# Gated delta net in an encoder layer: the output norm's squares, gate product and root product change engines, and two small steps of the recurrence are rewritten

### What is the reference?

```python
def _gated_delta_chunked(q, k, v, g, beta):
    ...
    lower = jnp.where(strict, jnp.einsum('bhnid,bhnjd->bhnij', kb, k) * decay, 0.0)
    tmat = lower + jnp.eye(c, dtype=jnp.float32)
    ...
    sol = lax.linalg.triangular_solve(tmat, rhs, left_side=True, lower=True, unit_diagonal=True)
    ...
    def step(state, inp):
        qg_i, kg_i, u_i, w_i, qk_i, gl_i = inp
        v_new = u_i - jnp.einsum('bhck,bhkv->bhcv', w_i, state)
        o_i = jnp.einsum('bhck,bhkv->bhcv', qg_i, state) + jnp.einsum('bhij,bhjv->bhiv', qk_i, v_new)
        state = state * gl_i[..., None, None] + jnp.einsum('bhck,bhcv->bhkv', kg_i, v_new)
        return state, o_i
...
    o = (o_fwd + o_bwd).transpose(0, 2, 1, 3)
    o = o * lax.rsqrt(jnp.mean(o * o, axis=-1, keepdims=True) + EPS) * g_out.astype(jnp.float32)
    o = o * jax.nn.silu(gate.astype(jnp.float32).reshape(b, s, DN_HEADS, DN_HEAD_V))
```

### What does the change do?

- ScalarE (r = 14, second half) no longer copies bank 6 to `of`; it writes the squares of bank 6 to `oq`.
- VectorE (r = 15) multiplies bank 6 by the gate into `og` and only then signals that the bank is free (`s_o`); then it sums the squares. Its product by the root at r = 17 is gone.
- GpSimd (r = 15) no longer makes the squares and the gate product; at r = 17 it makes the product by the root (`oy`).
- The two scalings at r = 5 (keys, queries) by GpSimd become one instruction over both.
- The first mask product of the solve (r = 3) by VectorE reads PSUM bank `bz(n)`, and waits for the matmul that puts `Mb` there, where it read `Mb` in SBUF.

```diff
@@ ScalarE, r == 14, s_ >= 8
                     m = n - 16
                     if m:
-                        act.wait_ge(o_g, m)
-                    act.copy(out=of, in_=bank(6)).then_inc(s_o, 1)
+                        act.wait_ge(o_ms, m)
+                    act.activation(out=oq, in_=bank(6), func=AF.Square).then_inc(o_sq, 1)
@@ VectorE
             elif r == 3:
-                dve.wait_ge(e_m, n + 1)
+                dve.wait_ge(l_z, upto(LZ, n, 3))
...
-                dve.tensor_tensor(out=joined(Vb[:, 7 * d_, :, :], d_, 0), in0=joined(Mb[n % 2], d_, 0), in1=..., op=ALU.mult).then_inc(l_v, 1)
+                dve.tensor_tensor(out=joined(Vb[:, 7 * d_, :, :], d_, 0), in0=joined(heads(bz(n)), d_, 0), in1=..., op=ALU.mult).then_inc(l_v, 1)
...
             elif r == 15 and s_ >= 8:
                 m = n - 16
                 dve.wait_ge(o_sq, m + 1)
-                if m >= 4:
-                    dve.wait_ge(o_y, m - 3)
+                if m:
+                    dve.wait_ge(o_y, m)
+                dve.tensor_tensor(out=og, in0=bank(6), in1=gate_s[:, t, :], op=ALU.mult).then_inc(s_o, 1)
                 dve.tensor_reduce(out=small[...], in_=heads(oq), axis=AX.X, op=ALU.add).then_inc(o_ms, 1)
-            elif r == 17 and s_ >= 8:
-                m = n - 16
-                dve.wait_ge(o_rs, m + 1)
-                dve.wait_ge(o_g, m + 1)
-                if m >= 2:
-                    dve.wait_ge(o_t, m - 1)
-                dve.tensor_tensor(out=oy[m % 2], in0=heads(og), in1=bc(small[...]), op=ALU.mult).then_inc(o_y, 1)
@@ GpSimd, r == 5
-                for a_ in range(2):
-                    ins = pool.tensor_tensor(out=kqg[n % 3][:, :, a_, :], in0=kqT[:, :, t, a_, :], in1=heads(eg[n % 2]), op=ALU.mult)
-                ins.then_inc(e_kq, 1)
+                pool.tensor_tensor(out=kqg[n % 3], in0=kqT[:, :, t, :, :], in1=bc(heads(eg[n % 2]).unsqueeze(2), [128, 4, 2, 128]), op=ALU.mult).then_inc(e_kq, 1)
@@ GpSimd
-            elif r == 15 and s_ >= 8:
+            elif r == 17 and s_ >= 8:
                 m = n - 16
+                pool.wait_ge(o_rs, m + 1)
                 pool.wait_ge(s_o, n + 1)
-                if m:
-                    pool.wait_ge(o_ms, m)
-                pool.tensor_tensor(out=oq, in0=of, in1=of, op=ALU.mult).then_inc(o_sq, 1)
-                if m:
-                    pool.wait_ge(o_y, m)
-                pool.tensor_tensor(out=og, in0=of, in1=gate_s[:, t, :], op=ALU.mult).then_inc(o_g, 1)
+                if m >= 2:
+                    pool.wait_ge(o_t, m - 1)
+                pool.tensor_tensor(out=oy[m % 2], in0=heads(og), in1=bc(small[...]), op=ALU.mult).then_inc(o_y, 1)
```

More of the change, by code:

```diff
@@ L266, in build_program @@
         Vn = [A.alloc("Vn%d" % i, [128, 4, 128], BF16) for i in range(2)]
-        of = A.alloc("of0", [128, 512], F32)
+        A.alloc("of0", [128, 512], F32)
         og = A.view("gbc", [128, 512], F32)
@@ L339, in build_program @@
         s_z, s_p1, s_y, s_p2, s_v, s_p3, s_s, s_po, s_o = (sem("s_" + k) for k in ("z", "p1", "y", "p2", "v", "p3", "s", "po", "o"))
-        o_sq, o_ms, o_ln, o_rs, o_g, o_y, o_t, o_e = (sem("o_" + k) for k in ("sq", "ms", "ln", "rs", "g", "y", "t", "e"))
+        o_sq, o_ms, o_ln, o_rs, o_y, o_t, o_e = (sem("o_" + k) for k in ("sq", "ms", "ln", "rs", "y", "t", "e"))
         ep_mm, ep_sq, ep_rs, ep_rc, ep_st, ep_ad = (sem("ep_" + k) for k in ("mm", "sq", "rs", "rc", "st", "ad"))
@@ L1468, in dve_dn @@
             beats(dve, dve_unit)
-            dve.wait_ge(o_y, 16)
+            dve.wait_ge(o_ms, 16)
             dve.sem_inc(ph["dve"], 1)
@@ L1491, in dve_unit @@
                     dve.wait_ge(s_z, 4)
-                dve.tensor_tensor(out=joined(Vb[:, 7 * d_, :, :], d_, 0), in0=joined(Mb[n % 2], d_, 0), in1=bc(joined(lmask(d_, 0), d_, 0).unsqueeze(1), [128, 4, 64, 1]), op=ALU.mult).then_inc(l_v, 1)
+                dve.tensor_tensor(out=joined(Vb[:, 7 * d_, :, :], d_, 0), in0=joined(heads(bz(n)), d_, 0), in1=bc(joined(lmask(d_, 0), d_, 0).unsqueeze(1), [128, 4, 64, 1]), op=ALU.mult).then_inc(l_v, 1)
             elif 4 <= r <= 9:
@@ L1509, in dve_unit @@
                 dve.wait_ge(o_sq, m + 1)
-                if m >= 4:
-                    dve.wait_ge(o_y, m - 3)
+                if m:
+                    dve.wait_ge(o_y, m)
+                dve.tensor_tensor(out=og, in0=bank(6), in1=gate_s[:, t, :], op=ALU.mult).then_inc(s_o, 1)
                 dve.tensor_reduce(out=small[:, 4 * (m % 4):4 * (m % 4) + 4], in_=heads(oq), axis=AX.X, op=ALU.add).then_inc(o_ms, 1)
-            elif r == 17 and s_ >= 8:
-                m = n - 16
-                dve.wait_ge(o_rs, m + 1)
-                dve.wait_ge(o_g, m + 1)
-                if m >= 2:
-                    dve.wait_ge(o_t, m - 1)
-                dve.tensor_tensor(out=oy[m % 2], in0=heads(og), in1=bc(small[:, 4 * (m % 4):4 * (m % 4) + 4].unsqueeze(2), [128, 4, 128]), op=ALU.mult).then_inc(o_y, 1)
         def gpsimd_program(pool):
@@ L1576, in gpsimd_program @@
             beats(pool, pool_unit)
-            pool.wait_ge(o_g, 16)
+            pool.wait_ge(o_y, 16)
             pool.sem_inc(ph["pool"], 1)
@@ L1654, in pool_unit @@
                 pool.tensor_tensor(out=gib[n % 2], in0=bc(identb.unsqueeze(1), [128, 4, 128]), in1=bc(gl[:, 4 * d_:4 * d_ + 4, t:t + 1], [128, 4, 128]), op=ALU.mult).then_inc(e_gi, 1)
-            elif r == 15 and s_ >= 8:
+            elif r == 17 and s_ >= 8:
                 m = n - 16
+                pool.wait_ge(o_rs, m + 1)
                 pool.wait_ge(s_o, n + 1)
-                if m:
-                    pool.wait_ge(o_ms, m)
-                pool.tensor_tensor(out=oq, in0=of, in1=of, op=ALU.mult).then_inc(o_sq, 1)
-                if m:
-                    pool.wait_ge(o_y, m)
-                pool.tensor_tensor(out=og, in0=of, in1=gate_s[:, t, :], op=ALU.mult).then_inc(o_g, 1)
+                if m >= 2:
+                    pool.wait_ge(o_t, m - 1)
+                pool.tensor_tensor(out=oy[m % 2], in0=heads(og), in1=bc(small[:, 4 * (m % 4):4 * (m % 4) + 4].unsqueeze(2), [128, 4, 128]), op=ALU.mult).then_inc(o_y, 1)
         def sync_program(sp):
```

### What does the profiler show before the change?

One profiled execution on the slowest core, in us unless ns is written; L12 is line 12 of the kernel. 1 busy time (PEld: TensorE's weight loads), 2 busy tenths in 40 slices (PEclk: granted clock), 3 DMA queues, 4 the chain that ended last, 5 costly groups with the idle time before them and its releaser, 6 DMA issues.

```text
span 1262.2 us, 23951 instructions; the slowest of 8 cores (1257.1 to 1262.2 us)
## 1 busy us (share of the span) xinstructions
PE 1147.4 (91%) x7959; PEld 616.5 (49%) x7959; DVE 635.1 (50%) x1039; ACT 614.6 (49%) x1264; POOL 485.0 (38%) x416
## 2 busy tenths in 40 slices
PE   2699899999799988886889999999999989999997
PEld 1245445455477777763434444434444434444443
DVE  4576565567488888882658996421121111212111
ACT  3466346665499988883557777721111111111111
POOL 0332325532588889994215552221102210000022
PEclk9899999999899999997999999999999999999999
DMA  8998253431200000009935958685741124442011
GB/s 177 152 172 139 30 100 57 81 78 35 51 2 3 3 3 2 3 2 204 188 72 113 177 95 121 100 147 104 133 69 49 67 51 83 68 83 51 17 50 67
DMA packets 103426, 101.00 MB, mean 80 GB/s; under 512 B 72296, under 2 KB 83828, under 8 KB 103308
## 3 DMA queue, kind: packets, MB, share of 16 engines
q0 software_dynamic: 22896, 45.13, 23.2%
q1 hardware_dynamic: 80412, 54.34, 18.6%
HBM read 112.91 MB, written 8.59 MB: 96 GB/s over the span
## 4 chain that ended last, share of the span: by engine, by line
PE 73%; ACT 6%; POOL 5%; issue 5%; DMA 5%; DVE 4%; POOLq 0%; SPq 0%; DVEq 0%; ACTq 0%
PE pb L734 21%; PE pb L746 12%; PE pb L887 7%; PE pb L777 4%; PE pb L761 4%; PE pb L795 4%; DMA arena<-arena 4%; PE pb L836 3%; PE pb L1050 2%; PE pb L948 2%; PE pb L963 2%; PE pb L1054 2%; POOL arena L1642 2%; PE pb L466 1%; DMA arena<-x 1%
## 5 line engine op out<-in xcount | busy, mean ns | idle before, releaser
L734 PE MATMUL pb<-arena 128*128 128x512 bf16 x1216 | 266.1, 382 | 5.9 <-DVE arena L654 3.5
L734 PEld LDWEIGHTS pb<-arena 128*128 128x128 bf16 x1216 | 119.7, 99 | 152.3 <-issue 11.2
L1390 DVE TENSOR_TENSOR arena<-pb,arena 128x512 bf16<-128x512 f32 x88 | 57.2, 686 | 226.5 <-ACT arena L1143 226.3
L1143 ACT ACTIVATE arena<-pb 128x512 bf16<-128x512 f32 x88 | 48.3, 595 | 219.8 <-PE pb L734 218.3
L746 PE MATMUL pb<-arena 128*128 128x512 bf16 x704 | 152.3, 379 | 0.0
L1258 ACT CAST arena<-pb 128x512 bf16<-128x512 f32 x224 | 124.4, 604 | 15.9 <-PE pb L1054 11.2
L1628 POOL DMA_DIRECT2D arena<-w_gu x40 | 21.5, 537 | 262.3 <-PE pb L734 203.2
L746 PEld LDWEIGHTS pb<-arena 128*128 128x128 bf16 x704 | 68.9, 98 | 83.1
L1050 PE MATMUL pb<-arena 128*128 128x128 bf16 x896 | 87.0, 220 | 22.9 <-DVE arena L1496 18.1
L687 POOL TENSOR_TENSOR arena<-arena 128x1024 f32<-128x1024 f32 x16 | 37.5, 2344 | 151.3 <-DVE arena L654 151.3
L1496 DVE TENSOR_TENSOR arena<-pb,arena 128x256 bf16<-128x256 f32 x192 | 78.7, 420 | 23.6 <-PE pb L1050 21.3
(11 more groups left out here) (215 smaller groups left out, 2221.1 us busy)
## 6 DMA issues: line engine op xcount, KB each, us to landing
arena<-w_gu POOLq DMA_DIRECT2D x44, 512.0 KB, 5.1
arena<-x SPq DMA_DIRECT2D x32, 512.0 KB, 6.4
out<-arena SPq DMA_DIRECT2D x16, 512.0 KB, 2.6
arena<-arena SPq DMA_DIRECT2D x24, 256.4 KB, 3.8
arena<-w_dn POOLq DMA_DIRECT2D x11, 512.0 KB, 7.8
arena<-w_inr POOLq DMA_DIRECT2D x4, 1024.0 KB, 15.1
arena<-w_ckv POOLq DMA_DIRECT2D x4, 1024.0 KB, 13.1
arena<-w_cqt POOLq DMA_DIRECT2D x1, 2048.0 KB, 30.4
```

The lines of the kernel that those rows point to most:

```text
L734: ins = pe.matmul(out=bank(B + 2 * a_ + nn), lhsT=w_[:, c, a_, :], rhs=h3T[:, c, CS[tg * 2 + nn]], start=c == 0, stop=c == 7)
L1390: dve.tensor_tensor(out=aT[(h // 2) % NFF][:, CS[h % 2]], in0=src, in1=sg[h % 2], op=ALU.mult).then_inc(f_at, 1)
```

### How long did it take before?

| | before |
|---|---|
| median of 3 runs | 1266.8 us |
| profiled execution, its own time | 1263.75 us |
| its span (slowest core) | 1262.2 us |
| mean granted TensorE clock of that core | 0.977 |
| busy PE / DVE / ACT / POOL | 1147.4 / 635.1 / 614.6 / 485.0 us |

### Faster or slower?

New time over old: 1.0241, so slower.

The changed kernel takes 1296.85 us (median of 4 runs, 1294.93 to 1302.09) against 1266.15 us before: 1.0241 times, 95% interval 1.0219 to 1.0264, or 30.7 us slower. Now and then one half of the chip runs an execution at a lower clock, whatever the kernel: the medians are over all executions, the ratios over the undisturbed ones alone.

The account below looks back on a forecast made before the run. The prediction took one loop through two TensorE waits to bound the delta net's second half: 10.9 us a unit instead of 8.2, about 13 units x 2.6 = 34 us more. It forecast 1300 us, range 1283 to 1316.

Parts of the forecast that it names:

- That GpSimd was the busiest engine and would be relieved, and that this would not decide: Delta net, second half: GpSimd, busy 32.46 of 33.00 us, loses work, but engine orders create two TensorE waits.
- The wait for bank 6: Second half, L1024: TensorE waits 1.3 to 1.8 us for VectorE's gate product, which stands behind the subtraction L1506.
- The wait of the transposes for the root product: Second half, L1110: transposes wait 1.4 to 1.5 us for GpSimd's root product, which stands behind the scaling.
- That both waits are on one loop: Second half: both TensorE waits lie on one loop, so a unit takes 10.9 us instead of 8.2.
- the five terms of the loop: L1024 to GpSimd's start 4.3, scaling 2.5, product 1.1, transposes and matmuls 1.6, subtraction and gate product 1.4 us.
- The other three (4.3, 1.1 and 1.4): Loop terms: L1024 to exponential's end and GpSimd's start 4.3, root product 1.1, subtraction and gate product 1.4 us.
- 13 units at 2.6 us, 34 us in all: Second half: about 13 of 16 units run with the longer loop before the pipeline drains, 13 x 2.6 = 34 us.
- GpSimd's work at 7.0 us a unit, VectorE's at 6.1: Second half, work per unit after the change: GpSimd falls to about 7.0 us, VectorE to about 6.1.
- That the first half and later stages hardly move, and that the clock might add some: Outside the second half hardly any change; more TensorE gaps could lower its clock there and add some us.
- The strongest way to the other side: Four units under way hide the waits: unit about 7.2 us, 13 us saved, 1253 us; faster by over 1% had 0.12.

### Why was the prediction right?

The main cause of the 30.7 us: the change put two products, which TensorE waits for, behind other work in the orders of VectorE and GpSimd. The first is the gate product, which frees a PSUM bank for the next unit; the second is the root product, which TensorE transposes. With only these two products moved one step earlier in the orders of the same engines, the changed kernel took 1266.32 us, 0.9999 times the kernel before. No instruction's own time explains any of the loss.

- *That GpSimd was the busiest engine and would be relieved, and that this would not decide.* GpSimd was busy for 32.68 of 33.01 us of the stage and is now busy for 25.24 of 44.16. With both products moved earlier it was busy for 24.95 of 32.99 us, and the kernel was still no faster than before. The Trainium skill (Perfetto Trace Analysis, section "Identifying the Most-Contended Engine") advises to improve the engine with the highest occupancy first; by that rule one would look for a gain. The traces show one only in part. The period stayed at 8.21 us, since TensorE's 7.2 us of work a unit and two waits for ScalarE's copies, 0.59 and 0.26 us, make up nearly as much. Where the pipeline drains the relief counts: with both products earlier the delta net took 257.9 to 261.6 us on the eight cores, 263.6 to 265.1 before. But the next stage opens with an array that a DMA brings; with both products earlier VectorE waited for it on all eight cores, up to 15.52 us, and nearly all of the 4 us was gone.
- *The wait for bank 6, predicted as 1.3 to 1.8 us a unit.* Measured 1.61 us, every unit: the bank is released by VectorE's gate product, which stands behind a subtraction whose input TensorE has yet to make. With this product alone moved one step earlier the kernel took 1274.52 us, 22.3 less than the changed kernel.
- *The wait of the transposes for the root product, predicted as 1.4 to 1.5 us.* Measured 1.28 us in the mean and 1.32 at most. GpSimd first runs the scaling of keys and queries, which needs a late exponential. With the root product alone one step earlier the kernel took 1287.46 us, 9.4 less than the changed kernel; an undisturbed loop shrank by 1.15 us, and on the profiled core about 4.3 us of the gain were lost because TensorE's clock fell to the 1.2 GHz level in four of eleven loops, against one of eleven in the changed kernel.
- *That both waits are on one loop, of 10.9 us instead of 8.2.* Measured 10.97 us. The proof is that the cuts add: 1.76 us from one move, 1.15 from the other, 2.76 from both. Had they been on parallel loops, one alone would have given next to nothing. Of the five terms of the loop two were off, and by luck they nearly cancelled: the scaling took 2.10 us up to the product's start where I put 2.5, and from the end of the product over the transposes and matmuls to the start of the subtraction it was 2.13 us where I put 1.6. The other three (4.3, 1.1 and 1.4) measured 4.26, 1.04 and 1.44.
- *13 units at 2.6 us, 34 us in all.* My own loop of 10.9 us gives 2.7 a unit, not 2.6. TensorE waited for the gate product 12 times and for the root product 13 times. The 11 full loops cost 31.2 us, the stage's first units 3.4 more (0.7 of it in the first half), and the last four units gave 3.4 back. I had not foreseen that they would give anything back: one of their loops was 10.71 us before, with VectorE waiting 3.17 us in it for GpSimd's squares, and is 6.77 now. It is 6.2 to 7.1 us in all four kernels in which GpSimd no longer makes the squares and the gate product, and 10.87 in the one that had only the two small parts, so this is the relief of GpSimd. That the total came so near, forecast 1300 us and measured 1296.85, is in part luck.
- *GpSimd's work at 7.0 us a unit, VectorE's at 6.1.* Both were mis-sized: 25.24 / 4 = 6.3 and 26.62 / 4 = 6.7 us. Neither mattered, as neither engine was the limit any more.
- *That the first half and later stages hardly move, and that the clock might add some.* The first half took 0.7 us more, and what follows the delta net 0.6 us more on the slowest core. The mean clock of that core is 0.978 after and 0.977 before; one of its loops, at a clock of 0.86, was 1.2 us longer than the others. The clock is no part of the main cause.
- *The strongest way to the other side, that four units under way hide the waits (1253 us).* They did not: the waits recur with every unit, since each engine takes its instructions in one fixed order and can't take another unit's work in between.

One expectation behind the prediction failed. From GpSimd's full queue I took 7 us off for the two small parts alone (one scaling instruction, the mask product read from PSUM). With these alone in the kernel before it took 1266.06 us, a ratio of 1.0005 (0.9986 to 1.0023). Most units came up to 0.2 us sooner each, until GpSimd's scaling started just ahead of VectorE's root product. That product then took 2.35 to 2.61 us instead of 0.68, TensorE waited up to 0.87 us for it, and a loop of 9.09 us followed.

Left open: why the clock fell repeatedly only where the root product alone was moved. The same wait of 1.61 us at the same place is in the changed kernel, with one such loop on the profiled core. Open too is what an earlier transfer for the next stage would bring: with both products earlier the delta net is about 4 us shorter than before, and this was not turned into time.

### What carries over to other kernels?

When a piece of work moves to another engine, look at where in that engine's order it lands: list what stands ahead of it there and what those instructions wait for, and follow that back to the engine that will wait for the piece. If the path closes into a loop, sum it with durations from the trace and compare it with the present period; the engine sums say only what the period can't go below. And before relieving a full engine, add up what else fills the period: here TensorE's work and its short waits came to 8.05 us beside GpSimd's 8.2. Look also at what the next stage waits for: a stage that ends sooner gains nothing if the next one starts with a transfer that does not.

### What did the runs show of the hardware?

- A VectorE product with both inputs in SBUF waits for a GpSimd product that is running. The root product (128 x 512, same types, same kernel) took 0.68 or 0.69 us in eight units, where it started ahead of GpSimd's scaling, and 2.35 to 2.61 us in four, where the scaling had started 0.1 to 0.3 us ahead of it. It also goes the other way: a scaling that started 0.01 us after the product took 2.67 us, one that started ahead of it 2.14.
- The mask product with both inputs in SBUF took 882 ns in the second half, while GpSimd was always busy, and 446 ns with the larger input read from PSUM, for the same 128 x 256 elements. The Trainium skill (SBUF — State Buffer, section "Who interferes with whom") says that a VectorE instruction with two SBUF inputs contends with a GpSimd instruction that reads SBUF; the two means agree with it. The input's type also changed, from bf16 to f32, but that is not what counts: in the kernel before, where it is bf16 throughout, the product took between 436 and 1164 ns.
- One GpSimd product of 1024 elements a partition took 2.14 us after the change, where two of 512 with the same operands took 2.73 us together before; in the kernel with the small parts alone the mean was 2.32 us.
- TensorE's clock can fall to the 1.2 GHz level for a part of single loops in which no wait was longer than 1.61 us: in four of eleven loops with the root product alone moved, in one of eleven in the changed kernel, with the same wait. Each such loop was 1.0 to 1.7 us longer.
